# Moving full-width products and small gate products about in the PE order of a hybrid decoder layer on 8 cores

## The edit

In every round but the last, one part is placed between `o` and `st` and one between `st` and `m_st`; they come out of the parts after `m_tro`. In the last round all parts that the list can take are used up before `o`, so PE's order is unchanged there; VectorE's first low halves come later, and what remains is given a place after each level's join. In the prologue PE does unit 1 ahead of the gates' four selecting products, ScalarE splits unit 3 after the norm's factor `r`, VectorE takes the low parts of units 3 and 4 later, and the gates' column products, which opened round 0, stand inside unit 7 of the prologue, at part 35.

```diff
+COLS_AT = 35
-         "w0", 1, "s1", 1, "x1", 2, "w1", 1, "s2", 1, "x2", 2, "w2", 1, "o", "st", "m_st", 2, "ms", "m_tro", 99]
-FIRST_ROUND = ["cols"] + ROUND
+         "w0", 1, "s1", 1, "x1", 2, "w1", 1, "s2", 1, "x2", 2, "w2", 1, "o", 1, "st", 1, "m_st", 2, "ms", "m_tro", 99]
-ROUNDS = [FIRST_ROUND] + [ROUND] * (H - 2) + [LAST_ROUND]
+ROUNDS = [ROUND] * (H - 1) + [LAST_ROUND]
...
-            for i in range(HI_SLOTS):
+            for i in range(HI_SLOTS - 1):
                 split_hi(act, i)
             a("ln", r_all[:, :], psum[:, 3, 0:TU], ACT.Ln, (a_pe, 0, "ss"), scale=1.0 / KT, bias=eps)
             a("r", r_all[:, :], r_all[:, :], ACT.Exp, scale=-0.5)
+            split_hi(act, 3)
             split_hi(act, 4)
...
-            for part in range(DONE[T0]):
+            for part in range(DONE[T1]):
                 unit_part(0, part)
             need(pe, (a_dve, 0, "gates"))
             for q in range(4):
                 ins = mm(psum[0:H, 3 + q, 0:TU], ident[0:4 * H, q * H:q * H + H], gates[:, :])
             ins.then_inc(*a_pe.step("sel"))
-            for part in range(DONE[T0], DONE[MV]):
-                if part == TQ_AT:
-                    transpose_own(0)
-                unit_part(0, part)
...
+            for part in range(DONE[T1], DONE[MV]):
+                if part == TQ_AT:
+                    transpose_own(0)
+                if part == COLS_AT:
+                    token_columns()
+                unit_part(0, part)
...
-            for n in range(HI_SLOTS):
+            for n in range(HI_SLOTS - 1):
                 split_lo(dve, n)
...
-            split_lo(dve, 4)
+            split_lo(dve, 3)
             need(dve, (a_pe, 0, "sel"))
...
             a("yf2", copy, yf[:, 2, F], psum[0:H, 6, 0:TU])
+            split_lo(dve, 4)
             split_lo(dve, 5)
...
-                    todo += [(OUT_TURN[x] + 1 + 2 * half, lambda x=x, half=half: split_half(dve, U_OUT + x, half))
+                    todo += [(max(4, OUT_TURN[x] + 1) + 2 * half, lambda x=x, half=half: split_half(dve, U_OUT + x, half))
...
                     join(lv)
+                    if h == H - 1 and lv < LEVELS - 1:
+                        go(before[f"p{lv + 1}"])
```

More of the change, by code:

```diff
@@ L1097, in m_tro @@
                     pe.transpose(b7[:, TRO:TRO + OWN], hm[0:OWN, :], ident[0:OWN, 0:OWN]).then_inc(*m_pe.step("tro"))
-                steps = dict(cols=token_columns, ss=ss, bc=bc, kk=kk, trv=trv, trk=trk, w0=w0, s1=s1, x1=x1, w1=w1, s2=s2, x2=x2, w2=w2, o=o, st=st, ms=ms,
+                steps = dict(ss=ss, bc=bc, kk=kk, trv=trv, trk=trk, w0=w0, s1=s1, x1=x1, w1=w1, s2=s2, x2=x2, w2=w2, o=o, st=st, ms=ms,
                              m_trk=m_trk, m_sc=m_sc, m_trv=m_trv, m_num=m_num, m_st=m_st, m_tro=m_tro)
```

## The program it belongs to

```python
def decoder_layer(x, st, ...):
    u = rmsnorm(x, norm_pre_mix)
    mo, new_st = mixer(u, st, w_in, ..., w_out, lead, chunk)
    x = x + rmsnorm(mo, norm_post_mix)
    u = rmsnorm(x, norm_pre_ffn)
    g, up = split(u @ w_gate_up)              # 2048 -> 2 x 5632
    x = x + rmsnorm((silu(g) * up) @ w_down, norm_post_ffn)

def mixer(u, st, ...):
    proj = u @ w_in                           # 8 mLSTM heads and 8 gated DeltaNet heads of 128, and their gates
    hm = rmsnorm(mlstm(...)) * sigmoid(mo)    # chunkwise, stabilised matrix memory
    og = rmsnorm(gdn(...)) * silu(gz)         # chunkwise delta rule with a triangular solve
    return concat(hm, og) @ w_out, new_states
```

## Where the time went without the edit

| | |
|---|---|
| times, 3 runs | median 961.24 us, 926.61 to 975.7 |
| the profiled execution | 935.22 us, span 933.4 us, cores 918.0 to 933.4 us |
| PE busy | 821.2 us, 88% of the span |
| DVE, ACT busy | 688.3 us (74%), 559.9 us (60%) |
| DMA moved | 230.46 MB, mean 247 GB/s |
| granted PE clock, mean of core 0 | 0.930 |

### Profiler output for the unedited kernel

One profiled execution on the slowest core, in us unless ns is written; L12 is line 12 of the kernel. 1 busy time (PEld: TensorE's weight loads), 2 busy tenths in 40 slices (PEclk: granted clock), 3 DMA queues, 4 the chain that ended last, 5 costly groups with the idle time before them and its releaser, 6 DMA issues.

```text
span 933.4 us, 12261 instructions; the slowest of 8 cores (918.0 to 933.4 us)
## 1 busy us (share of the span) xinstructions
PE 821.2 (88%) x4564; PEld 593.5 (64%) x4564; DVE 688.3 (74%) x971; ACT 559.9 (60%) x745; POOL 33.5 (4%) x97
## 2 busy tenths in 40 slices
PE   4899999999999999999988778999877887876686
PEld 3698888888888888888865544555444443443444
DVE  4787667767676777767678497989787778877686
ACT  5555455545545555554557385877666666666664
POOL 1001010100101010010100000000000000000000
PEclk9897999999999999999989798999989879999797
DMA  8973346344534634453399899999999999999991
GB/s 262 334 231 136 137 145 216 115 156 160 192 137 135 217 124 147 170 187 141 123 308 344 288 326 339 343 340 334 336 341 335 334 343 341 332 337 336 341 344 69
DMA packets 33931, 230.46 MB, mean 247 GB/s; under 512 B 4400, under 2 KB 4784, under 8 KB 6736
## 3 DMA queue, kind: packets, MB, share of 16 engines
q1 hardware_dynamic: 32752, 226.86, 71.7%
q0 software_dynamic: 832, 2.18, 0.7%
q10 hardware_dynamic: 288, 0.63, 0.3%
HBM read 227.19 MB, written 2.47 MB: 246 GB/s over the span
## 4 chain that ended last, share of the span: by engine, by line
PE 57%; DMA 23%; DVE 11%; ACT 5%; issue 3%; SPq 1%; ACTq 0%; DVEq 0%
PE psum L845 33%; DMA raw<-in_w_down 18%; PE psum L849 9%; DVE wlo L447 8%; PE psum L851 7%; PE psum L850 7%; DMA raw<-in_w_gate_up 4%; ACT whi L441 2%; DMA raw<-in_w_in 2%; ACT sg L609 1%; ACT fe L609 1%; DVE wlo L454 0%; DVE wlo_states L447 0%; PE psum L970 0%; DVE zw L1191 0%
## 5 line engine op out<-in xcount | busy, mean ns | idle before, releaser
L441 ACT ACTIVATE whi<-raw 128x2048 fp32r<-128x2048 f32 (+1 forms) x197 | 367.9, 1882 | 158.4 <-PE psum L845 49.7
L447 DVE TENSOR_TENSOR wlo<-raw,whi 128x2048 fp32r<-128x2048 f32 (+1 forms) x126 | 277.8, 2236 | 42.6 <-ACT whi L441 42.4
L845 PE MATMUL psum<-whi,u 128*100 128x512 f32 x352 | 149.3, 424 | 52.8 <-DVE wlo L447 30.7
L454 DVE TENSOR_TENSOR wlo<-raw,whi 128x1024 fp32r<-128x1024 f32 x142 | 169.5, 1217 | 7.8 <-ACT whi L441 7.7
L849 PE MATMUL psum<-u_hl,whi 128*128 128x276 f32 x512 | 164.9, 322 | 0.0
L851 PE MATMUL psum<-u_hl,wlo 128*128 128x276 f32 x512 | 152.5, 298 | 0.0
L850 PE MATMUL psum<-u_hl,whi 128*128 128x276 f32 x512 | 152.0, 297 | 0.0
L845 PEld LDWEIGHTS psum<-whi,u 128*100 128x100 f32 x352 | 60.9, 173 | 119.2 <-DVE wlo L447 70.3
L845 PE MATMUL psum<-wlo,u 128*36 128x512 f32 x304 | 125.2, 412 | 0.0
L849 PEld LDWEIGHTS psum<-u_hl,whi 128*128 128x128 f32 x512 | 100.2, 196 | 8.4 <-issue 4.6
L850 PEld LDWEIGHTS psum<-u_hl,whi 128*128 128x128 f32 x512 | 100.7, 197 | 0.5
(11 more groups left out here) (265 smaller groups left out, 1034.9 us busy)
## 6 DMA issues: line engine op xcount, KB each, us to landing
raw<-in_w_gate_up SPq DMA_DIRECT2D x76, 1024.0 KB, 31.4
raw<-in_w_in SPq DMA_DIRECT2D x64, 1024.0 KB, 6.2
raw<-in_w_down SPq DMA_DIRECT2D x37, 1024.0 KB, 32.2
raw<-in_w_out SPq DMA_DIRECT2D x16, 1024.0 KB, 12.9
raw_states<-in_w_gate_up SPq DMA_DIRECT2D x12, 1024.0 KB, 32.2
raw_states<-in_w_down SPq DMA_DIRECT2D x6, 1024.0 KB, 33.4
x_t<-in_x_t SPq DMA_DIRECT2D x4, 552.0 KB, 10.8
states<-in_states SPq DMA_DIRECT2D x1, 1028.0 KB, 24.3
```

The costliest lines, as they stand in the source:

```text
L441: act.activation(whi[HI_AT[u]][:, a:b], raw[RAW_AT[u]][:, a:b], ACT.Copy).then_inc(hi_done, 1)
L447: eng.tensor_tensor(wlo[RAW_AT[u]][:, a:b], raw[RAW_AT[u]][:, a:b], whi[HI_AT[u]][:, a:b].bitcast(F32), ALU.subtract).then_inc(lo_done, 1)
L454: ins = dve.tensor_tensor(wlo[RAW_AT[u]][:, at], raw[RAW_AT[u]][:, at], whi[HI_AT[u]][:, at].bitcast(F32), ALU.subtract)
L845: return pe.matmul(out, a, b, start=start, stop=stop, skip_group_check=True)
```

## A guess before measuring

PE was taken as the limit up to about 465 us, then the load at 338 GB/s. Savings of 9, 5 and 2 us, summed as 16 to 20, from 935.2 us gave 917 us, range 900 to 940.

## Timing with the edit

New time over old: 0.9962, so close to no change.

The kernel after took 922.94 us (median of 14 runs, 919.72 to 924.76) and the kernel before 928.07 us (median of 14). The ratio is 0.9962, with a 95% interval of 0.9944 to 0.9981: faster, by 0.4% where 1.9% was forecast. Timed once more, the whole change came to 0.9944 (0.9924 to 0.9964). Disturbed executions, which stand among the times of before, are left out of all ratios. Most of the other timed executions of before took 924 to 930 us, less than the 935.2 us of its profiled one.

The account below looks back on a forecast made before the run.

Parts of the forecast that it names:

- The clock drop at the round's end: End of each round: full products between o, st and m_st remove most of seven half-clock drops; 9 us likely, 12 if all.
- The prologue: Prologue: unit 1 put ahead and an earlier r remove PE's 2.97 us gates wait, perhaps the slow stretch; 3 to 6, say 5.
- The last round: Last round: PE's 2.75 us wait on tinv goes; with the load saturated, only a short later gap gains: 2 us.
- the move of the column products: Prologue, part 35: the column products are as long there as before and save nothing by themselves.
- The load as the limit of the second half: After about 465 us: load of the last 148 units limits at 338 GB/s; PE's earlier savings move it one for one.
- The base: Whole kernel: the sum of 16 to 20 us was taken from the profiled execution's 935.2 us, giving 917 us.

## Looking back

### Why the prediction was wrong

The forecast was a gain of 16 to 20 us, or 917 us: 9 from the clock drop at the rounds' ends, 5 from the prologue, 2 from the last round. The change gained 0.4%, 3.5 us, in one comparison and 0.6%, 5.2 us, in another. The main cause is the move of the column products, which the forecast gave no price. With it round 1 starts at 132.4 us (mean of the three traces that have the new prologue whole), with the columns back at the head of round 0 and the rest of the new prologue kept at 128.1 us (mean of two), and with the old prologue and the spread at 129.7 us (mean of two). So the move costs 4.2 us, and it turns the prologue from a forecast gain of 5 us into a loss of 2.7. The last round, put down as a gain of 2 us, costs about 1.7. Only the spread of full products in the rounds gains what was forecast: alone it takes the time to 0.9905 of before, 8.8 us. 8.8 from the times, less 2.7 and 1.7 from the traces, is 4.4 us, between the two measured gains.

- **The clock drop at the round's end, "9 as the likely sum": right.** In the kernel before, 2.8 us of small products (o, st, m_st) ran one behind the other, PE was busy all through, and then the granted clock was 0.50, the 1.2 GHz level, for 3.4 us. With a full part on each side of st it stays at 1.00, 2.4 GHz, and a round takes 53.29 instead of 54.65 us. One round saves 1.36 us, a little less than the 1.7 us put down. In the profiled execution of before the slowest core had the drop in all seven rounds, 9.5 us at 1.36 us each, but 8 of the 48 rounds 1 to 6 of the eight cores had no drop to lose. The Trainium skill ("TensorE: Matmul & The Clock Gate", section "HAM oscillation — how this bites in real kernels") puts such falls down to gaps in which PE idles while it waits for a load. The trace differs here: there was no gap, PE's rows follow each other from 397.72 to 400.51 us, and nothing but small products stood directly ahead of the fall.

- **The prologue, "say 5": this step failed.** The wait of 2.97 us for the gates did go, and unit 2 starts at 35.0 instead of 40.9 us (38.8 and 39.1 in two other kernels with the old prologue, so the lead is about 4 us). The forecast said that the column products "are as long at part 35 as before, and save nothing by themselves", and so gave their move no price. It has one, in two pieces. The first is the clock. The columns last 4.9 to 7.3 us wherever they stand, and on every core of every traced kernel the granted clock falls to 0.50 at 2.0 to 5.3 us after their start. At part 35 that falls on unit 7's full products, which then start 0.23 to 0.24 us apart for 5.7 us (67.65 to 73.34), and round 0's first products run at half clock behind them as before. The second is cover: the columns had run beside 3.2 us of VectorE's work between unit 7 and round 0; uncovered, it makes PE wait 2.62 us for cols. That wait stands on all 24 cores of the three traces with the columns at part 35, and on none of the 40 others. Between 20 us and round 1 PE stood at half clock for 14.4 us in the mean in those three traces and for 10.7 us in the two with the columns moved back. An estimate from these numbers: of the 4.2 us, 2.6 are the wait and the remaining 1.6 the clock (3.7 us more at half speed is at most 1.9 us of work). The times agree: with only the columns moved back the ratio was 0.9896 (0.988 to 0.9912), against 0.9962 and 0.9944 (0.9924 at the least) for the whole change. The earlier gates by themselves bring round 1 forward by 1.1 us in one pair of kernels (129.0 against 130.1, both with the new last round) and by 2.1 us in another (127.3 against 129.4, both with the old one), not 5. Their worth in time was 0.9896 against 0.9923 on one chip in the first pair, 2.5 us, and 0.9887 against 0.9905 on two chips in the second; the intervals overlap in both.

- **The last round, 2 us: the sign was wrong.** The forecast said that the 2.75 us wait for tinv would go, as the low halves stand ahead of it no more. It goes, at the first level. But the halves were not taken away: two units' worth, 4.62 us on VectorE, now stands in one block inside that level's chain, and two halves ahead of each of some later copies of pb. PE waits 2.10 us there and 1.49 us at level 5. From the last round's start to the first feed-forward product the four kernels with the new order took 74.5 to 74.9 us in the mean, the four with the old one 72.1 to 74.1, so it costs about 1.7 us (74.75 less 73.0, the means of the four). The granted clock moves this stretch too: with the old order the nine cores that stood at half clock for about 10 us in it took 71.1 us, those with 16 us and more 73.1 to 74.5. At like half clock the new order is longer all the same: 74.3 against 71.9 us at 13 to 14 us of it (16 cores against 4), 75.1 against 73.9 at 16 to 17.4 us (15 against 9). By the times alone this is not settled: with the spread and the old prologue the new order gave 0.9923 and the old one 0.9905 on the same chip, which points the same way, but the intervals overlap.

- **The load as the limit of the second half: right.** Between 600 and 850 us it runs at 340 to 342 GB/s on every core of the kernels after and with the spread alone, with the DMA engines at 0.99 to 1.00. From the first feed-forward product to the end the cores took 389.7 to 391.6 us in the mean in each of the seven traces with a change, however early they came to it, so what PE gained ahead of it came through. The profiled execution of before is a poor measure of this: its load ran at 337 to 338 GB/s and that part took 394.3 us. With the spread alone the first feed-forward product starts at 523.2 instead of 531.7 us, 8.5 us sooner, but 2.5 of these stand ahead of the columns, where the two programs are the same; the 8.8 us of the times (7.2 to 10.4) is the better number. The Trainium skill ("HBM Reference", section "Specifications (TRN2)") gives a core about 358 GB/s while the other core of its pair loads too; the trace's 342 is close under that.

- **The base.** The forecast took its sum from the profiled execution's 935.2 us, while most of the timed executions of before took 924 to 930 us. The same 18 us taken from 928 us would have been 910 us. So it is luck that 917 us lies within 6 us of the measured 922.9, and no sign that the steps were right: the gain was a fifth to a third of the forecast.

What stays open: whether it is the narrowness of the small products that lets the clock fall or something else that they share, which no run varied; the exact split of the price of the columns' move; and by the times alone, what the earlier gates and the last round's order are worth one by one.

### What to carry to other kernels

In this kernel a long run of small products cost twice: its own time, and half clock for the full products behind it. Try some full products between them where they can be parted, read the granted clock to see whether it helped, and where they can't be parted, leave them where they cover another engine's work. When a block of work is moved, ask what it covered in its old place and what will stand behind it in the new one; "as long as before" is no reason for a price of zero. When work is moved off one link of a dependent chain and stays on the same engine, look for the next link that it will hold. And set the profiled execution beside the timed ones before a forecast is taken from it: here it was 7 us slower than most of them, some 2 in the prologue and 4 in the feed-forward part.

### What the runs showed of the hardware

PE's granted clock fell to 0.50 with PE busy without a gap, behind 2.8 us of small products. Two stretches of full products, 0.9 us each, between them held it at 1.00, in rounds 1 to 6 on all eight cores of every kernel that had the spread. Busy time hid the drop: 54.75 of 55 us in both cases. In the kernel before, the rounds that had the drop all took 54.63 to 54.67 us and the others 53.2. On every core the rounds without it came first, and once it had come it came in every round behind; the round in which it first came differed from core to core, from round 0 on three of them to round 4 on one. So the same program, on the same chip, had the drop in seven rounds on one core and in three on another.
